# Scale and shift on x ahead of its split, with all six modulation vectors contracted on TensorE in column groups

### What is the reference?

```python
cond = jax.nn.silu(c)
mod = cond @ ada_w[l] + ada_b[l]                       # 1024 -> 6 x 1024
sh1, sc1, gt1, sh2, sc2, gt2 = [m[:, None, :] for m in jnp.split(mod, 6, axis=-1)]
h = rms_norm(x, norm_mix_g[l]) * (1.0 + sc1) + sh1
y = retention(h, ret_w_in[j], ret_w_out[j])            # q, k, v, g = split(h @ w_in); rotate q, k
x = x + (1.0 + gt1) * y
h = rms_norm(x, norm_mlp_g[l]) * (1.0 + sc2) + sh2
x = x + (1.0 + gt2) * squared_relu_mlp(h, mlp_w1[l], mlp_w2[l])
return rms_norm(x, final_norm_g)
```

### Which lines change?

x is turned and kept raw (`xraw`); VectorE multiplies it by the gain and adds the shift (`make_h`), and that h is what is split, so the key weights are split plainly and no key bias is needed; `h_own` is copied from the split h. All modulation sums are done on TensorE: a stationary block of 32 equal columns of cond is multiplied with four blocks of a unit, each into its own quarter of the output partitions, so that each of the 48 units costs four float32 products of 256 columns. The 32 units of the late four vectors follow the key weights directly and come ahead of the query weights; their products stand between the key products, in eight batches of four units. Bias rows are added once, and small products or transposes bring the rows to where they are used. The keys' first tiles are processed in another order, with the x tiles' second half turned between them.

```diff
+QUAD = 32
+GROUPS = P // QUAD
...
+    return [("mod1", kt, i) for i in range(2)]
...
 STREAM += [("xt", tile) for tile in range(TT // 2, TT)]
 for u in range(1, KEY_UNITS):
-    STREAM += MOD1[u] + [("w", W_K01 + u)]
-STREAM += [("w", w) for w in range(W_K23, W_Q + 2)]
-for k in range(KT):
-    STREAM += [("mod", GT1, k), ("mod", SC2, k)]
-STREAM.append(("bias", GT1))
-STREAM += [("w", w) for w in range(W_Q + 2, W_V)]
-for tile in range(TT):
-    STREAM += [("x", tile), ("mod", SH2, tile), ("mod", GT2, tile)]
-STREAM.append(("bias", GT2))
+    STREAM += mod1_units(2 * u) + mod1_units(2 * u + 1) + [("w", W_K01 + u)]
+STREAM += [("w", w) for w in range(W_K23, W_Q)]
+LATE_ORDER = (GT1, GT2, SC2, SH2)
+LATE_MODS = [("mod", m, k) for m in LATE_ORDER for k in range(KT)]
+STREAM += LATE_MODS
+STREAM += [("w", w) for w in range(W_Q, W_V)]
+STREAM += [("x", tile) for tile in range(TT)]
 STREAM += [("w", w) for w in range(W_V, W_MLP)]
...
                 free_after = SLOT_GROUPS[group][3]
                 if BEFORE[p] is None and free_after:
 
                     sp.wait_ge(unit_used, through(free_after))
+                    sp.wait_ge(h_own_done, 1)
                     if group == "z":
 
                         sp.wait_ge(q_roped, 2)
...
-                        sp.wait_ge(*mod1_done(before[1], 4 * before[2] + 3))
-                    elif before[:2] == ("mod", SC2):
-                        if before[2] == 0:
-                            sp.wait_ge(sc2_scaled, 1)
-                        else:
-                            sp.wait_ge(sc2_added, before[2])
-                    elif before[0] in ("mod", "bias"):
-                        sp.wait_ge(mod_added, summed_through(before))
+                        sp.wait_ge(mod1_acc, 2 * before[1] + before[2] + 1)
+                    elif before in LATE_MODS:
+                        sp.wait_ge(late_acc, LATE_MODS.index(before) + 1)
                     else:
                         sp.wait_ge(*split_done(before))
...
                         act.wait_ge(rcol_done, TT)
                     act.activation(split_part(s, 0), staged_unit(p), ACT.Copy, scale=rcol[:, i:i + 1]).then_inc(hi_made, 1)
-                elif unit[1] < W_Q:
-                    u = unit[1] % KEY_UNITS
-                    act.wait_ge(mods1_done, u + 1 if unit[1] < W_K23 else KEY_UNITS)
-                    for i in range(2):
-                        last = act.activation(split_part(s, 0)[:, half(i)], staged_unit(p)[:, half(i)], ACT.Copy,
-                                              scale=gains[:, 0, 2 * u + i:2 * u + i + 1])
...
-            def mod1_scale(kt, first=0, end=KT):
-                for k in range(first, end):
-                    if k % 4 == 0:
-                        act.wait_ge(*arrived(POS["mod1", kt, k // 4]))
-                    act.activation(mod1_panel(kt, k) if k else mod1_row(kt), mod1_panel(kt, k), ACT.Copy, scale=cond[:, k:k + 1])\
-                        .then_inc(mod1_scaled, 1)
...
+            for k in range(KT):
+                last = v.tensor_scalar(cond_cols[:, k, :], ones[:, 0:QUAD], cond[:, k:k + 1], None, ALU.mult)
+            last.then_inc(cond_cols_done, 1)
...
+            def read_x(i):
+                dve.wait_ge(xt_turned, 2 * i + 2)
+                v.tensor_scalar(xraw[:, 4:8, chunk(i)], four(bank[XT_BANKS[2 * i + 1]][:, :]), 1.0, None, ALU.mult).then_inc(xt_raw[1], 1)
+            def make_h(kt, part):
+                dve.wait_ge(xt_raw[kt // 4], 4 * part + 4)
+                dve.wait_ge(mods1_done, kt + 1)
+                x = xraw[:, kt, half(part)]
+                v.tensor_scalar(x, x, gains[:, 0, kt:kt + 1], shifts[:, 0, kt:kt + 1], ALU.mult, ALU.add).then_inc(h_made, 1)
+            def h_low(kt, part):
+                dve.wait_ge(h_hi, h_count(kt, part))
+                low(xt[:, 1, kt, half(part)], xraw[:, kt, half(part)], xt[:, 0, kt, half(part)]).then_inc(h_lo, 1)
...
-            def sum_mod1(kt, ks):
-                for k in ks:
-                    if k % 4 == 0:
-                        dve.wait_ge(*arrived(POS["mod1", kt, k // 4]))
-                    if k == 0:
-                        dve.wait_ge(cond_done, 1)
-                        v.tensor_scalar(mod1_row(kt), mod1_panel(kt, 0), cond[:, 0:1], None, ALU.mult).then_inc(mod1_added[0], 1)
-                    else:
-                        dve.wait_ge(*mod1_done(kt, k - 1))
-                        v.scalar_tensor_tensor(mod1_row(kt), mod1_panel(kt, k), cond[:, k:k + 1], mod1_row(kt), ALU.mult, ALU.add)\
-                            .then_inc(mod1_added[0], 1)
...
-            def add_key_bias(unit):
-                pair, u = divmod(unit, KEY_UNITS)
-                into = key_bias_rows[pair]
-                dve.wait_ge(*arrived(POS["w", unit]))
-                for i in range(2):
-                    kt = 2 * u + i
-                    w = staged_unit(POS["w", unit])[:, half(i)]
-                    if kt == 0:
-                        v.tensor_scalar(into, w, shifts[:, 0, 0:1], None, ALU.mult).then_inc(key_bias_added, 1)
-                    else:
-                        dve.wait_ge(key_bias_added, KT * pair + kt)
-                        v.scalar_tensor_tensor(into, w, shifts[:, 0, kt:kt + 1], into, ALU.mult, ALU.add).then_inc(key_bias_added, 1)
...
+                v.scalar_tensor_tensor(gains[:, 0, kt:kt + 1], sums[:, 0:1], bias1[:, 0, kt:kt + 1], gain32[:, 0, kt:kt + 1],
+                                       ALU.add, ALU.mult)
+                v.tensor_tensor(shifts[:, 0, kt:kt + 1], sums[:, 1:2], adab[SH1][:, kt:kt + 1], ALU.add).then_inc(mods1_done, 1)
...
+                    make_h(kt, part)
+                if kt % 2 == 0:
+                    weights_lo(W_K01 + kt // 2, 1)
+                for part in range(2):
+                    h_low(kt, part)
+                if kt + 1 < KT:
+                    mods1(kt + 1)
             weights_lo(W_K23, 2)
-            take_key_bias(0)
-            for u in range(KEY_UNITS):
-                add_key_bias(W_K23 + u)
-            def mod_step(m, k, into):
-                panel = staged_unit(POS["mod", m, k])
...
-                v.scalar_tensor_tensor(k_even, even, bias_even, cos, ALU.add, ALU.mult)
-                v.scalar_tensor_tensor(k_odd, even, bias_even, sin, ALU.add, ALU.mult)
-                v.scalar_tensor_tensor(odd_sin, odd, bias_odd, sin, ALU.add, ALU.mult)
-                v.scalar_tensor_tensor(odd_cos, odd, bias_odd, cos, ALU.add, ALU.mult).then_inc(k_read, 1)
+                v.tensor_tensor(k_even, even, cos, ALU.mult)
+                v.tensor_tensor(k_odd, even, sin, ALU.mult)
+                v.tensor_tensor(odd_sin, odd, sin, ALU.mult)
+                v.tensor_tensor(odd_cos, odd, cos, ALU.mult).then_inc(k_read, 1)
...
+            def mod1_rows_acc(kt):
+                if kt:
+                    pe.wait_ge(mods1_done, kt)
+                for i in range(2):
+                    pe.wait_ge(*arrived(POS["mod1", kt, i]))
+                    for g in range(GROUPS):
+                        last = mm(mod1_sum(kt)[g * QUAD:(g + 1) * QUAD, :], cond_cols[:, GROUPS * i + g, :], mod1_panel(kt, GROUPS * i + g),
+                                  start=i == 0, stop=i == 1)
+                    last.then_inc(mod1_acc, 1)
+            def mod1_cols(kt):
+                pe.wait_ge(mod1_read, kt + 1)
+                for m in range(2):
+                    last = mm(mod1_sum(kt)[:, m:m + 1], mod1_rows[:, kt, chunk(m)], quad_first[:, :], start=True, stop=True)
                 last.then_inc(mod1_summed, 1)
 
-            def key_bias_sums(pair):
-                pe.wait_ge(key_bias_added, KT * (pair + 1))
-                for c in range(HEADS):
-                    last = mm(bank[SUM_BANK][:, KEY_BIAS_AT + c:KEY_BIAS_AT + c + 1], key_bias_rows[pair][:, chunk(c)], ones[:, 0:1],
-                              start=True, stop=True)
-                last.then_inc(key_bias_summed, 1)
-            def keys(kt, first_unit, m, part, b):
-                unit = ("w", first_unit + kt // 2)
+            def late_mods(batch):
+                for unit in LATE_MODS[4 * batch:4 * batch + 4]:
+                    m, k = unit[1:]
+                    pe.wait_ge(*arrived(POS[unit]))
+                    b, a = divmod(LATE_ORDER.index(m), 2)
+                    at = slice(a * QUARTER, (a + 1) * QUARTER)
+                    for g in range(GROUPS):
+                        last = mm(bank[LATE_BANKS[b]][g * QUAD:(g + 1) * QUAD, at], cond_cols[:, k, :],
+                                  staged_unit(POS[unit])[:, g * QUARTER:(g + 1) * QUARTER], start=k == 0, stop=k == KT - 1)
+                    last.then_inc(late_acc, 1)
+            def keys(kt, first_unit, n, a):
+                h, part = KEY_SETS[n]
+                unit, m = ("w", first_unit + kt // 2), 2 * (h % 2) + a
                 cols = slice((kt % 2) * HALF + m * P, (kt % 2) * HALF + (m + 1) * P)
```

(214 more changed lines are left out.)

280 lines of the change are left out of this document (66 added, 214 removed).

### What does the profiler show before the change?

The page is one execution under the profiler, slowest core; times in us unless marked ns, Lnnn a source line. Parts: engine busy times, 40 slices in busy tenths (PEclk is TensorE's granted clock), DMA queues, the critical chain, the costliest instruction groups (busy, mean ns, idle before and its releaser), DMA issues.

```text
span 411.3 us, 4715 instructions; the slowest of 8 cores (404.4 to 411.3 us)
## 1 busy us (share of the span) xinstructions
PE 361.0 (88%) x1656; PEld 295.0 (72%) x1656; DVE 335.3 (82%) x424; ACT 225.7 (55%) x330; POOL 78.1 (19%) x75
## 2 busy tenths in 40 slices
PE   0369699999989677899999999989987999999993
PEld 0358488888868445689978887768865888888882
DVE  3699964699977999985699828988957999888884
ACT  1487441220423543475652119978658998797952
POOL 0235450026566667000000000011010000000000
PEclk9997979999999996999999999999996999999998
DMA  7997685034299948999979992599999999999901
GB/s 198 328 323 240 249 281 182 0 102 155 56 307 314 295 147 230 292 286 339 349 262 303 349 324 78 192 294 325 316 344 345 337 303 321 353 340 335 308 11 51
DMA packets 29052, 104.51 MB, mean 254 GB/s; under 512 B 3490, under 2 KB 3618, under 8 KB 28900
## 3 DMA queue, kind: packets, MB, share of 16 engines
q1 hardware_dynamic: 28516, 102.83, 76.5%
q0 software_dynamic: 368, 1.31, 1.0%
q10 hardware_dynamic: 144, 0.07, 0.1%
HBM read 103.67 MB, written 0.52 MB: 253 GB/s over the span
## 4 chain that ended last, share of the span: by engine, by line
PE 32%; DVE 28%; issue 28%; DMA 7%; ACT 2%; POOL 1%; SPq 1%; POOLq 0%; DVEq 0%; ACTq 0%
PE bank L1122 9%; PE bank L1124 8%; PE bank L1123 8%; DVE wsplit L737 8%; DMA stage<-mod_in 4%; PE bank L1307 3%; DMA keys_stage<-xtok_in 3%; DVE gt_sum L865 2%; DVE xt L737 2%; DVE mod_rows L795 2%; DVE krot L892 1%; DVE bank L994 1%; DVE scratch L894 1%; DVE krot L893 1%; DVE scratch L895 1%
## 5 line engine op out<-in xcount | busy, mean ns | idle before, releaser
L737 DVE TENSOR_TENSOR wsplit<-stage,wsplit 128x1024 fp32r<-128x1024 f32 x55 | 71.6, 1343 | 11.7 <-ACT wsplit L511 11.7
L511 ACT ACTIVATE wsplit<-stage 128x1024 fp32r<-128x1024 f32 x55 | 56.8, 1059 | 38.3 <-PE bank L1124 25.0
L1122 PE MATMUL bank<-xt,wsplit 128*128 128x512 f32 x128 | 52.9, 413 | 5.3 <-DVE wsplit L750 3.1
L1123 PE MATMUL bank<-xt,wsplit 128*128 128x512 f32 x128 | 51.5, 402 | 0.0
L1124 PE MATMUL bank<-xt,wsplit 128*128 128x512 f32 x128 | 51.3, 401 | 0.0
L737 DVE TENSOR_TENSOR wsplit<-mlp_stage,wsplit 128x1024 fp32r<-128x1024 f32 x32 | 37.4, 1219 | 6.4 <-ACT wsplit L511 6.3
L1122 PEld LDWEIGHTS bank<-xt,wsplit 128*128 128x128 f32 x128 | 25.0, 195 | 11.8 <-DVE wsplit L750 3.5
L511 ACT ACTIVATE wsplit<-mlp_stage 128x1024 fp32r<-128x1024 f32 x32 | 31.6, 1056 | 0.0
L1122 PE MATMUL bank<-wsplit,h_own 128*128 128x512 f32 x48 | 21.1, 440 | 10.6 <-DVE wsplit L737 6.8
L1124 PEld LDWEIGHTS bank<-xt,wsplit 128*128 128x128 f32 x128 | 25.0, 195 | 5.6
L1122 PE MATMUL bank<-wsplit,h2t 128*128 128x512 f32 x64 | 26.3, 412 | 2.6 <-DVE h2t L737 2.6
(11 more groups left out here) (191 smaller groups left out, 856.2 us busy)
## 6 DMA issues: line engine op xcount, KB each, us to landing
stage<-weights_in SPq DMA_DIRECT2D x60, 512.0 KB, 9.9
stage<-mod_in SPq DMA_DIRECT2D x34, 512.0 KB, 7.2
mlp_stage<-weights_in SPq DMA_DIRECT2D x32, 512.0 KB, 12.9
rows_stage<-weights_in SPq DMA_DIRECT2D x15, 512.0 KB, 12.1
stage<-xtok_in SPq DMA_DIRECT2D x9, 512.0 KB, 13.3
zt_stage<-weights_in SPq DMA_DIRECT2D x8, 512.0 KB, 9.4
x_stage<-weights_in SPq DMA_DIRECT2D x7, 512.0 KB, 10.2
zt_stage<-mod_in SPq DMA_DIRECT2D x6, 512.0 KB, 14.0
```

Of the source, the lines that this page charges most:

```text
L511: act.activation(split_part(s, 0), staged_unit(p), ACT.Copy).then_inc(hi_made, 1)
L737: return v.tensor_tensor(into, value, high.bitcast(F32), ALU.subtract)
L1122: mm(into, stationary(0), moving(0), start=start, stop=False)
L1123: mm(into, stationary(0), moving(1), start=False, stop=False)
```

### What were the times without the change?

| what | value |
|---|---|
| time of two runs, us | 414.0 and 430.36 (median 422.18) |
| profiled execution, us | 413.1 |
| span of its slowest core (core 7), us | 411.3 |
| spans of the eight cores, us | 404.4 to 411.3 |
| PE, DVE, ACT, POOL busy, us | 361.0, 335.3, 225.7, 78.1 |
| read from HBM | 103.67 MB, 253 GB/s over the span |
| chain that ended last | PE 32%, DVE 28%, issue 28%, DMA 7% |

### Did it help?

The kernel now needs 6.9% more time.

The changed kernel takes 442.03 us against 413.41 us: ratio 1.0689, 95% interval 1.0651 to 1.0728. The profiled execution's slowest core spans 438.0 us, against 411.3 us. In some executions the cores of one die get a lower granted clock and take some per cent longer, so the times compared here come from executions, or from cores, without that.

A forecast was written before the change was run, and what follows sets the result against it. Bound first by x's arrival and preparation, later by TensorE: 413 + 41 (products) - 20 (idle) - 4 (clock) - 2 (key bias sums) - 4 (column sums) = 424, less about 1 for first units in the x wait: 423 us, range 403 to 440.

The forecast's parts named there:

- slower as the likeliest outcome: Whole kernel: chance 0.44 of slower by over 2%, 0.25 of within 2%, 0.31 of faster by over 2%.
- The price of the column-group products: PE's 48 modulation units: only neighbours of two groups overlap, an estimated 0.86 us a unit, 41 us in all.
- some 20 us of PE's idle time: Ahead of the scores: about 20 of PE's 37 us idle go as steps leave VectorE; first x wait stays.
- The strongest way to the other side: PE's 48 units: all four groups overlap fully, costing 21 us, for about 403 us; no separate chance given.
- the 4 us from the clock: Slow clock at 30 to 60 us (0.78) and 110 to 182 us (0.93) gives back some 4 us.
- 4 us from the column sums: The later column sums leave PE, saving some 4 us.
- The second pair of kt steps in the first key half: Keys' second pair should start some 5 us sooner, as the first-stage sums leave VectorE.

### Why was the prediction right in direction and wrong in size?

The forecast was 423 us, 403 to 440, with slower as the likeliest outcome. The measured time is 442.03 us, 1.069 times the kernel before and outside the range.

**The main cause.** TensorE got 48 units of modulation products ahead of the scores, about 23 us of work, and none of its idle time went to pay for them. In the medians of the eight cores its busy time up to the scores rose from 149.2 to 175.2 us, and its idle time stayed, 37.4 and 38.7 us. The idle time stayed because of the order in which ScalarE and VectorE do their work. In the first key half ScalarE must copy the modulation sums of the next kt (a kt is one of the eight steps of the contraction) before it may make the high parts of this kt's h. PE makes those sums only behind all products of the kt before, so each kt's h comes late. PE waited 14.7 us between 40 and 104 us, in waits of up to 3.4 us, and its clock was 0.92 there. With only this copy moved behind the high parts, on a second chip, the waits fell to 1.0 us, the idle time up to the scores to 23.4 us, and the scores started at 197.1 instead of 213.8 us. The kernel then took 433.4 us against 428.7 us for the kernel before on the same chip (one execution of each). The second cause is of the same kind: VectorE stood 40.5 us at the split of the first query weights, which arrive behind 32 late units, with rotations of the keys queued behind it. With both moved, and nothing of the change left out, the kernel on a third chip took 430.5 us against 431.3 us, ratio 0.9981 (0.9961 to 1.0001), with 21.2 us of idle time up to the scores.

**The price of the column-group products was mis-sized.** The prediction took it that the two instructions of one float32 product can't overlap each other, and from that only neighbours of two groups would, so that a unit of four products would cost 0.86 us, 41 us in all. Measured were 1.86 us for a batch of four late units, 0.465 us a unit, and about 1.04 us for the two units of a first-stage kt. That is 32 x 0.465 + 8 x 1.04 = 23 us, 18 us less than forecast. A float32 product of 256 columns over the whole width takes 0.43 us in the same trace, so the four groups ran practically side by side. The Trainium skill, "TensorE: Matmul & The Clock Gate", in "Measured speedup vs the span model", gives 2.38 times for three column groups. The trace agrees in kind: four groups gave 4 x 0.43 / 0.465 = 3.7 times.

**The idle time was forecast to go, and it stayed.** This is the step that failed. The prediction said that some 20 us of PE's idle time ahead of the scores would go, since VectorE's multiply-adds went. On the slowest core it rose by 4.3 us, from 37.1 to 41.4, a miss of 24 us; in the median of the eight cores it rose by 1.3 us. The prediction counted the work that leaves VectorE and not the new chain that each kt must now pass: products on PE, a copy on ScalarE, column products on PE, gain and shift on VectorE, then h, its high part and its low part. In the kernel before, x was split whatever the modulation was, and the gain was needed for the weights alone. The prediction also overlooked that the engines take their queues in order, though the order of the calls stands in the changed kernel. The kernel's ScalarE program has the copy for kt + 1 ahead of the high parts for kt. With the copy and the rotations moved, the idle time was 16 us below that of the kernel before (21.2 against 37.4 us), so the forecast of 20 us was near what the change can give in a better order.

**The strongest way to the other side** was that all four groups overlap, with 403 us. They did overlap, and the time was 442 us, since that sum had the same 20 us of vanishing idle time in it. So the right direction was in part luck: with the measured price of the products in place of 41 us, the same sum gives some 405 us, faster than the kernel before. In the sum the products were 18 us too dear, the idle time 24 us too low, and the 4 us from the clock and 4 us from the column sums didn't come: -18 + 24 + 4 + 4 = 14 of the 19 us by which 423 us missed. Another 2 us lie between the profiled execution of the changed kernel, from which the idle time is read, and the median of its executions (439.9 and 442.0 us; 413.1 and 413.4 us for the kernel before). Some 3 us are not accounted for.

**The rest of the forecast.** The second pair of kt steps in the first key half started at 47.2 instead of 50.9 us, 3.7 us sooner, where some 5 us was forecast. Little changes behind the scores: 221.4 us against 221.5. The 4 us for column sums that leave PE didn't come back there: PE was busy for 1.9 us less and idle for that much more, with a clock of 0.97 against 0.98. The 4 us hoped for from the clock ahead of the scores didn't come either: on core 7 it is 0.94 in both kernels, as the new waits brought slow stretches of their own.

**What stays open.** The start of the scores moved by 16.7 us with the copy moved alone, by 4.7 us with the rotations moved alone and by 22.0 us with both, but only the last is read on one chip; the clocks of the runs differ, so how the gain divides is known roughly. The kernel with both moves wasn't run on the first chip, and part of its gain, 5.8 of the 22.0 us, is a higher clock; whether that clock comes from the missing waits alone isn't shown. On the third chip the changed kernel had no execution in which all cores kept the clock of 0.90 and more. Whether the two-moves kernel could be made faster than the kernel before, by query weights ahead of part of the late units, wasn't tried.

### What carries over to other kernels?

When work moves to another engine, write down the chain that one step of the loop must now pass, engine by engine in each queue's own order, and look for a call that waits for the *next* step's data ahead of one that the present step needs. Moving one such call here was worth 16.7 us, a little more than the 15 us that all batches of late products take on TensorE. Work taken off an engine gives nothing by itself: 54.6 us less on VectorE left TensorE's idle time where it was, until the order of the calls was changed too.

### What did the runs show of the hardware?

- Four float32 products of 128x32 by 128x256 in four column groups took 0.465 us together, where one of 128x128 by 128x256 takes 0.43 us. Their 32 weight loads of 106 to 151 ns each also went into the 1.86 us of a batch, so the loads overlapped products or one another.
- After each of the longer waits of the first key half (3.40 us, three of them) PE ran slower for a while. These lines of the changed kernel follow the third: starts are 0.23 us apart, then 0.43 us, then 0.23 us again, the two levels of 2.4 and 1.2 GHz. After the waits of 1.75 us they stayed at 0.23 us. The slow stretch of the third lasted from 87.5 to 90.9 us and cost an estimated 1.6 us, half of its length. So such a wait cost more than its length.

```profile
86.83 0.40 PE L1045 MATMUL bank<-xt,wsplit 128*128 128x512 f32 x1
87.06 0.39 PE L1046 MATMUL bank<-xt,wsplit 128*128 128x512 f32 x1
...
88.31 0.63 PE L1044 MATMUL bank<-xt,wsplit 128*128 128x512 f32 x1
88.73 0.63 PE L1045 MATMUL bank<-xt,wsplit 128*128 128x512 f32 x1
...
91.61 0.40 PE L1045 MATMUL bank<-xt,wsplit 128*128 128x512 f32 x1
91.85 0.39 PE L1046 MATMUL bank<-xt,wsplit 128*128 128x512 f32 x1
```

- The same kernel before took 413.4, 428.7 and 431.3 us on three chips (the second from one execution), with whole-run granted clocks of its cores of 0.96 to 0.99 in the profiled execution on the first, 0.88 to 0.91 on the second and 0.89 to 0.93 on the third. A difference of 4% between chips is more than half of what was to be explained. The kernel with both moves had a clock of 0.99 to 1.00 on all cores up to the scores and 0.85 to 0.86 behind them, where the kernel before had 0.98 to 0.99 on the first chip.
